# An encoder block on eight cores: the pooled branch's input products placed inside the last head of each sequence, with new buffers

## The edit

The u products leave the u stage, which is gone. In the last head of each sequence, `u_unit` stands where the other heads have `unit`: the first half of u's columns for tile i in step i of `pass1`, the second half for tile t in step t of `pass2`. Their banks are `ps_unit`, and ScalarE alone empties them (`u_evac`). So that they have somewhere to go, u lies in six pieces over buffers that the last head doesn't need any more at that time. The last head's late y work goes into the first eight steps of the pool stage. The weights for u take the place of `wqk` (first half, loaded in step 9 of head 2's `pass2`) and a new `wub` (second half, at the start of the last head); `wmx` and the first two `wza` are loaded in steps 4, 8 and 12 of the last head's `pass2`; half of `wout` goes into `wog`. As `wqk` and `wog` are used, the next sequence's `wqk` is loaded at the start of the output stage and its `wog` after that stage.

```diff
 # TensorE
+            def u_unit(sq, j):
+                hf, t = j // NT, j % NT
+                n = sq * 2 * NT + j
+                if j == 0:
+                    e.wait_ge(wua_ld, 16 * (sq + 1))
+                    e.wait_ge(a_un, (sq + 1) * NH * NU)
+                if j == NT:
+                    e.wait_ge(wub_ld, 16 * (sq + 1))
+                if j >= 2:
+                    e.wait_ge(a_ut, n - 1)
+                w_ = (wua, wub)[hf]
+                mm(ps_unit[j % 2], [(xT[:, c, t * 128:(t + 1) * 128], w_[:, c, :]) for c in range(8)]).then_inc(p_ut, 1)
...
                     if h + 1 < NH:
                         unit(H + 1, i)
+                    else:
+                        u_unit(sq, i)
...
                     if h + 1 < NH:
                         unit(H + 1, NT + t)
+                    else:
+                        u_unit(sq, NT + t)
                     y_slot(H, t)
...
             def second(sq):
-                e.wait_ge(wu_ld, 16 * (sq + 1))
                 e.wait_ge(a_b, n_b(sq, NH - 1, True, NT - 1) + 1)
                 e.wait_ge(v_sp, 2 * NT * (H + 1))
-                for t in range(NT):
-                    n = sq * NT + t
-                    for hf in range(2):
-                        if t >= 2:
-                            e.wait_ge(a_ut if hf == 0 else v_ut, n - 1)
-                        mm(ps_ut[(t % 2) * 2 + hf], [(xT[:, c, t * 128:(t + 1) * 128], wu[:, c, hf * 512:(hf + 1) * 512])
-                                                      for c in range(8)]).then_inc(p_ut, 1)
-                    y_slot(H, NT + t)
-                for k in range(2 * NT, NSL):
-                    y_slot(H, k)
                 e.wait_ge(v_h, NT * (H + 1))
-                e.wait_ge(a_ut, (sq + 1) * NT)
-                e.wait_ge(v_ut, (sq + 1) * NT)
+                e.wait_ge(a_ut, (sq + 1) * 2 * NT)
...
                         e.wait_ge(v_ya, 2 * u)
+                        if u - sq * 4 * NG < NSL - NT:
+                            y_slot(H, NT + u - sq * 4 * NG)
 # ScalarE
+            def u_evac(sq, j):
+                hf, t = j // NT, j % NT
+                n = sq * 2 * NT + j
+                e.wait_ge(p_ut, n + 1)
+                if hf == 1 and 7 <= t < 15:
+                    e.wait_ge(v_ks, n_pp(sq * NH + NH - 1, True, min(2 * (t - 7) + 1, NT - 2)) + 1)
+                e.copy(u_at(hf, t), ps_unit[j % 2]).then_inc(a_ut, 1)
...
             def second(sq):
-                for t in range(NT):
-                    n = sq * NT + t
-                    e.wait_ge(p_ut, 2 * n + 1)
-                    if t == 0:
-                        e.wait_ge(v_sp, 2 * NT * (H + 1))
-                    e.copy(utok[:, t, 0:512], ps_ut[(t % 2) * 2]).then_inc(a_ut, 1)
 # VectorE
             def second(sq):
-                for t in range(NT):
-                    n = sq * NT + t
-                    y_evac(H, NT + t)
-                    y_tile(H, NT + t)
-                    e.wait_ge(p_ut, 2 * n + 2)
-                    e.tensor_copy(utok[:, t, 512:1024], ps_ut[(t % 2) * 2 + 1]).then_inc(v_ut, 1)
...
                         e.tensor_copy(plT[:, u % 2, 1, :], ps_nb).then_inc(v_pl, 1)
+                        k = NT + u - sq * 4 * NG
+                        if k < NSL + 1:
+                            y_evac(H, k)
+                            y_tile(H, k)
 # GpSimd
-                    if t in W_AT and h < NH - 1 and H + 2 < NSEQ * NH:
+                    if t in W_AT and h < NH - 2:
                         load_wqk(H + 2, W_AT.index(t))
+                    if t == W_AT[0] and h == NH - 2:
+                        e.wait_ge(p_un, (H + 1) * NU + Q_LAST)
+                        e.dma_start(out=wua[:, :, :], in_=rows(win_d, 0, 512)).then_inc(wua_ld, 16)
+                    if h == NH - 1 and t in (4, 8, 12):
+                        if t == 4:
+                            e.dma_start(out=wmx[:, :, :], in_=rows(wmix_d, 0, 256)).then_inc(wmx_ld, 16)
+                        else:
+                            p = t // 4 - 2
+                            e.dma_start(out=wza[p][:, :, :], in_=rows(win_d, 1024 + p * 256, 256)).then_inc(wza_ld[p], 16)
...
                 for oc in range(2):
                     load_w3(sq, oc)
+                e.dma_start(out=wog[:, :, :], in_=rows(wout_d, 512, 512)).then_inc(wo_ld[1], 16)
                 e.wait_ge(p_mx, 8 * NG * (sq + 1))
                 e.wait_ge(v_ya, 8 * NG * (sq + 1))
-                e.dma_start(out=wout[:, :, :], in_=rows(wout_d, 0, 1024)).then_inc(wo_ld, 16)
+                e.dma_start(out=wout0[:, :, :], in_=rows(wout_d, 0, 512)).then_inc(wo_ld[0], 16)
...
                 if more:
+                    e.wait_ge(p_f2, (sq + 1) * 8 * NG)
+                    load_wqk((sq + 1) * NH, 0)
+                    load_wqk((sq + 1) * NH, 1)
                     x_root(sq + 1, 0)
...
                     e.wait_ge(p_o, sq * NT)
+                    load_wog(H0)
...
+                    if h == NH - 1:
+                        e.wait_ge(p_num, NT * H)
+                        e.dma_start(out=wub[:, :, :], in_=rows(win_d, 512, 512)).then_inc(wub_ld, 16)
...
-                    if h == NH - 1:
-                        e.dma_start(out=wu[:, :, :], in_=rows(win_d, 0, 1024)).then_inc(wu_ld, 16)
                     pass2(sq, h)
                     e.wait_ge(p_b, n_b(sq, h, True, NT - 1) + 1)
-                    if H + 1 < NSEQ * NH:
+                    if h + 1 < NH:
                         load_wog(H + 1)
```

More of the change, by code:

```diff
@@ L177, in build @@
         with contextlib.ExitStack() as st:
[L178 to L182, removed]
+            pad(st, "padc0", 8224)
+            u_kt = tile(st, "u_kt", [8, 512], BF16)
+            pad(st, "padc1", 20544 - 16416)
+            wza1 = tile(st, "wza1", [8, 256], BF16)
+            wza0 = tile(st, "wza0", [8, 256], BF16)
+            pad(st, "padc2", 28768 - 28736)
             wmx = tile(st, "wmx", [8, 256], BF16)
@@ L185, in build, with u_at, ya_at, wout_at @@
             sz = tile(st, "sz", [2, 512])
-        with contextlib.ExitStack() as st:
-            pad(st, "padd0", 16 * S)
+            pad(st, "padc3", 41088 - 41056)
+            u_qp = tile(st, "u_qp", [8, 512], BF16)
+            pad(st, "padc4", 49312 - 49280)
+            ya_0 = tile(st, "ya_0", [4, S], BF16)
+            wub = tile(st, "wub", [8, 512], BF16)
+            u_q0 = tile(st, "u_q0", [8, 512], BF16)
+        with contextlib.ExitStack() as st:
+            pad(st, "padc5", 65696)
+            ya_4 = tile(st, "ya_4", [2, S], BF16)
+        with contextlib.ExitStack() as st:
+            pad(st, "padc6", 100000)
+            u_dg = tile(st, "u_dg", [7, 512], BF16)
+        with contextlib.ExitStack() as st:
+            pad(st, "padd0", 8224)
             mgT = tile(st, "mgT", [8, S], BF16)
-            pad(st, "padd1", 160)
+            pad(st, "padd1", 96)
+            wout0 = tile(st, "wout0", [8, 512], BF16)
+        with contextlib.ExitStack() as st:
+            pad(st, "padd2", 82080)
             w3 = tile(st, "w3", [2, 4, 8, 128], BF16)
-            wout = tile(st, "wout", [8, 1024], BF16)
             tA = tile(st, "tA", [2, 512]); tB = tile(st, "tB", [2, 512])
         with contextlib.ExitStack() as st:
-            pad(st, "pade", 32 * S + 160)
+            pad(st, "pade", 82080)
             xre = tile(st, "xre", [2, 1024])
             yo = tile(st, "yo", [2, 1024])
+        wza = (wza0, wza1)
+        wua = wqk
+        def u_at(hf, t):
+            if hf == 0:
+                return (u_qp if t < 8 else u_q0)[:, t % 8, :]
+            if t < 7:
+                return u_dg[:, t, :]
+            if t < 15:
+                return u_kt[:, t - 7, :]
+            return vtok.rearrange("p a b -> p (a b)")[:, 0:512]
+        def ya_at(oc, gc):
+            if oc < 4:
+                return ya_0[:, oc, gc]
+            if oc < 6:
+                return ya_4[:, oc - 4, gc]
+            return wqk.rearrange("p a b -> p (a b)")[:, (oc - 6) * S + gc.start:(oc - 6) * S + gc.stop]
+        def wout_at(c, hf):
+            return (wout0 if hf == 0 else wog)[:, c, :]
         def bank(name, n=512):
@@ L533, in second @@
                                 e.wait_ge(a_za, 2 * (u - 1) + oh + 1)
[L534 removed]
+                            mm((ps_b, ps_u0)[oh], [(wza[p % 2][:, c, oh * 128:(oh + 1) * 128], xT[:, c, gc]) for c in range(8)]).then_inc(p_za, 1)
                         if u == sq * 4 * NG:
```

48 lines of the change are left out of this document (24 added, 24 removed).

## The program it belongs to

```python
h = rms_norm(x, norm_pre_g)
u_a, z_a, q, k, v, o, z_b, gates, g_a, g_b = split(h @ w_in)
# branch A: pooling over windows of 2, 4, 8 and 16 tokens, one window for each group of 256 channels
pooled = multiscale_pool(u_a)                 # window mean minus the token
mixed  = einsum('bsgc,gcd->bsgd', pooled, pool_mix_w)
y_a    = mixed * pool_scale * silu(z_a)
# branch B: mLSTM matrix memory, 4 heads of 256, chunks of 128 tokens, one scan in each direction
q, k   = silu(centred_depthwise_conv([q, k], width 5))
hb     = rms(h_forward + h_backward);  y_b = hb * sigmoid(o) * silu(z_b)
# merge and output
merged = sigmoid(g_a + b0) * (y_a @ w_proj_pool) + sigmoid(g_b + b1) * (y_b @ w_proj_mlstm)
out    = x + rms_norm(merged @ w_out)
```

## Baseline

| | us |
|---|---|
| three runs, median | 1999.78 |
| three runs, lowest and highest | 1996.33, 2277.09 |
| the profiled execution, its own time | 1998.8 |
| its span on the slowest core (core 2) | 1997.4 |
| spans of the eight cores | 1973.1 to 1997.4 |
| TensorE's matmuls busy on core 2 | 1792.4 (90%) |
| VectorE, ScalarE, GpSimd busy | 915.8, 750.0, 497.3 |

### Profiler output for the unedited kernel

How to read it: one execution, slowest core, us unless ns; L and a number is a source line. 1 busy time by engine, 2 the same in 40 slices (tenths; PEclk the granted TensorE clock), 3 DMA queues, 4 the chain that set the end, 5 groups by cost and what they waited for, 6 DMA issues and landing times.

```text
span 1997.4 us, 34252 instructions; the slowest of 8 cores (1973.1 to 1997.4 us)
## 1 busy us (share of the span) xinstructions
PE 1792.4 (90%) x10105; PEld 947.1 (47%) x10290; DVE 915.8 (46%) x2421; ACT 750.0 (38%) x1623; POOL 497.3 (25%) x687
## 2 busy tenths in 40 slices
PE   3889999997899999998779999999878999999965
PEld 2435555554444544444334556565544454444422
DVE  3436757574652411112761675766647242111122
ACT  4545555553322312112435555555433132211122
POOL 2102213030220123233760030302213010332245
PEclk9999999995899999999999999999769999999999
DMA  9120302111340643341752012110120244432245
GB/s 225 43 32 1 44 12 32 24 22 22 54 54 1 64 64 29 35 42 66 237 205 32 1 22 33 23 22 12 22 43 1 32 48 60 43 38 26 22 148 190
DMA packets 138337, 106.19 MB, mean 53 GB/s; under 512 B 70064, under 2 KB 121392, under 8 KB 138032
## 3 DMA queue, kind: packets, MB, share of 16 engines
q0 software_dynamic: 123760, 51.42, 22.2%
q1 hardware_dynamic: 14400, 52.57, 7.8%
HBM read 138.62 MB, written 16.78 MB: 78 GB/s over the span
## 4 chain that ended last, share of the span: by engine, by line
PE 75%; DVE 8%; issue 7%; POOL 4%; DMA 4%; ACT 2%; DVEq 1%; POOLq 0%; SPq 0%; ACTq 0%
PE ps_u L305 28%; PE ps_b L305 20%; PE ps_n L305 11%; PE ps_s L305 5%; PE ps_p L305 5%; PE ps_y L305 3%; DMA xin<-x 3%; POOL yo L1168 2%; DVE yo L1029 2%; DVE diag L811 1%; PE ps_n L527 1%; PE ps_s L401 1%; DVE ksc L863 1%; POOL rso L1163 1%; ACT tmp L596 1%
## 5 line engine op out<-in xcount | busy, mean ns | idle before, releaser
L305 PE MATMUL ps_u<-xT,wqk 128*128 128x512 bf16 x984 | 238.6, 385 | 9.8 <-DMA wqk<-w_in 3.9
L305 PE MATMUL ps_b<-wog,xT 128*128 128x512 bf16 x990 | 239.2, 382 | 2.6 <-issue 1.1
L1146 POOL TENSOR_TENSOR mgT<-tA,tB 128x512 bf16<-128x512 f32 x64 | 80.8, 1263 | 324.6 <-DVE tB L1018 324.6
L305 PE MATMUL ps_u<-qkpre,diag 128*128 128x512 bf16 x612 | 150.9, 378 | 6.2 <-ACT qkt L596 4.8
L1110 POOL TENSOR_SCALAR cbf<-cst,gx 128x512 bf16<-128x512 f32 x120 | 83.7, 697 | 292.6 <-DVE cst L881 264.3
L305 PEld LDWEIGHTS ps_u<-xT,wqk 128*128 128x128 bf16 x1024 | 96.9, 99 | 109.3 <-issue 16.3
L305 PEld LDWEIGHTS ps_b<-wog,xT 128*128 128x128 bf16 x1024 | 96.2, 98 | 102.4 <-issue 3.3
L881 DVE SCALAR_TENSOR_TENSOR cst<-cst,gx,ps_p 128x512 f32<-128x512 f32 x168 | 125.6, 747 | 13.3 <-DVE ktok L936 2.8
L624 ACT CAST qkpre<-ps_u 128x512 bf16<-128x512 f32 x128 | 74.8, 586 | 145.8 <-PE ps_u L305 143.7
L936 DVE COPY ktok<-ps_s 128x256 bf16<-128x256 bf16 x128 | 37.2, 291 | 189.5 <-PE ps_s L401 188.3
L305 PE MATMUL ps_b<-wv,xT 128*128 128x256 bf16 x768 | 124.0, 315 | 0.0
(11 more groups left out here) (190 smaller groups left out, 3399.3 us busy)
## 6 DMA issues: line engine op xcount, KB each, us to landing
xin<-x SPq DMA_DIRECT2D x32, 512.0 KB, 6.9
xre<-x SPq DMA_DIRECT2D x32, 512.0 KB, 4.4
y<-yo SPq DMA_DIRECT2D x32, 512.0 KB, 2.9
wqk<-w_in POOLq DMA_DIRECT2D x16, 512.0 KB, 7.5
wog<-w_in POOLq DMA_DIRECT2D x16, 512.0 KB, 8.8
w<-w_in POOLq DMA_DIRECT2D x32, 256.0 KB, 5.1
wv<-w_in POOLq DMA_DIRECT2D x8, 512.0 KB, 7.9
wu<-w_in POOLq DMA_DIRECT2D x2, 2048.0 KB, 15.8
```

What stands on the lines that cost most here:

```text
L305: ins = e.matmul(out, l, r, start=(i == 0), stop=(i == n - 1))
L1146: e.tensor_tensor(mgT[:, oc, g * 512:(g + 1) * 512], tA[:, k, :], tB[:, k, :], ALU.add).then_inc(g_mg, 1)
```

## Measured

Change in run time: -5.0%.

The changed kernel takes 1897.84 us (median of 4 runs, 1895.54 to 1899.08) against 1998.05 us (median of 4, 1994.02 to 2277.09): a ratio of 0.9504, with a 95% interval of 0.9483 to 0.9524. The forecast was 1897 us. Its profiled execution took 1895.54 us. In some executions all four cores of one die show a lower mean clock (0.816 to 0.828 in one of 2203.37 us in run 5) and take longer, as the one of 2277.09 us here; the ratios leave these out.

The account below looks back on a forecast made before the run. The slowest core sets the time: its last heads have idle and slow-clock time, then a pure TensorE u stage. Core 2: 1997.4 - 107.2 + 1.4 + 1.5 = 1893.1; core 0's later 1895.3 gave 1897 us, range 1886 to 1908.

Parts of the forecast that it names:

- The clock, on which most hung: Last head's filled passes: both run at granted clock 1.00, as head 2's do; the first pass had 0.54 before.
- (a): Last head: half clock stays; 1988 us if only in the first pass (2%), 2131 us with the second too (2%).
- (b): Last head: the fuller work draws the clock to a mean of some 0.8, 30 us more a sequence, 1957 us; 2%.
- The first pass: Last head's first pass, filled with u groups: 48.9 us, taken from head 2's 48.80 with two corrections; 59.0 before.
- The 1.6 us for the four C units: First pass: four of head 2's 16 units have 5 products and become 8; cost 1.6 us, between 0.4 and 2.6.
- The second pass and the border: Last head's filled second pass takes 72.4 us, then 0.9 us wait before the pool stage's first pooling.
- Rival (c): Last head's second pass: the chain from numerators to h adds to the u group, 15 us more a sequence, 1927 us; 4%.
- The pool stage: Late y work moved here: 12 transposes cost 0.7 us a sequence on TensorE, VectorE's part nothing; stage some 79.5 us.
- Rival (d): Pool and output stages: moved y work or late `wqk` load costs its upper bound, 1920 us; 5%.
- (e): Last head: u groups wait for late `wub` or `wua` loads, 10 us in each sequence, 1917 us; 2%.
- The late `wqk`: Start of the output stage: the next sequence's 1 MB load competes with x loads; 1.5 us, bounds nothing and 8.5.
- Which core is last: Whole kernel: core 0 at 1895.3 us ends later than core 2 at 1893.1, the slowest before.

Follow-up runs that it names:

- run 5: The changed kernel measured again, unchanged, against the kernel before: ratio 0.9516; its text compares six traces with the late `wqk` load and two without.
- Run 3: The changed kernel with u's first half in the second pass, its second half in a separate stage, the first pass unfilled: 1969.84 us, ratio 0.9879.
- run 1: The kernel before, u stage kept, plus 16 groups of 8 unread products in each last head's first pass: 1982.56 us, ratio 0.9938.
- run 4: The changed kernel with ScalarE's copy of the u group ahead of `tmp` in the last head's second pass: 1914.9 us, ratio 0.9612.
- Run 7: The changed kernel with the output stage starting per token group and the first two z_a groups ahead of the pooling: 1893.3 us, ratio 0.9498.
- run 2: The changed kernel with only u's first half moved, the second half a stage of its own behind the last head: 1927.76 us, ratio 0.9667.

## Review

### Why the prediction was right, and where it was not

**The clock, on which most hung: right.** Both filled passes run at 1.00, and the merge stage stayed there. Rivals (a) and (b) fell with that. The rule of the Trainium skill ("TensorE: Matmul & The Clock Gate", section "Seeing it yourself"), by which dense matmuls on several cores of a die are held at 13/16, did not show in these traces, where TensorE is busy for 71.55 of 73 us at 1.00 and no core has a level other than 1.00 and 0.50. That doesn't refute the rule: every core's times count from its own start, so the rows don't show how many cores of a die were dense at the same moment. Run 3 shows that the half clock was real and would have stayed in a pass left thin; run 1 that filling alone removes it.

**The first pass: right.** 48.95 us against 48.9. The 1.6 us for the four C units that become u groups was the middle between 0.4 and 2.6; that the sum fits to 0.1 us is partly luck, as no run measures this term or the 1.5 us for the diagonal matrices by itself.

**The second pass and the border: right.** 73.17 us against 72.4 + 0.9. Single parts were off: the border wait is 0.71 us, its releaser now ScalarE's last copy, and the pass itself 72.5. Rival (c), where the copy stands in the chain to h, needed the copy ahead of `tmp`; run 4 made that and it cost 8.9 us a sequence. I had given it 15, from the thin pass's idle time; even with the copy in the chain it is 8.9.

**The pool stage: right.** 80.40 against 79.73 us on most cores (80.61 against 79.94 on core 2): +0.67 us for the 12 transposes priced at 0.7 (the "some 79.5 us" in the list of signs left that term out). The y work on VectorE is hidden, as core 2's timeline shows: it stands between the copy and the next pooling and no product waits for it. Run 7, which takes the z_a products out of that place, shows that they are the cover: there TensorE waits 1.54 us.

```profile
576.05 0.69 DVE L1049 CAST plT<-ps_n 128x512 bf16<-128x512 f32 x1 [0.39 <-PE ps_n L574]
576.66 0.68 DVE L969 TENSOR_TENSOR ybT<-ps_y,mgh 128x512 bf16<-128x512 bf16 x1
577.26 0.48 DVE L980 SCALAR_TENSOR_TENSOR yb<-hst,rsh,gst 128x256 bf16<-128x256 f32 x1
```

Rival (d) fell with it, and so did (e): between 453 and 575 us the only wait of TensorE that isn't its own issue is 0.59 us for `sp`.

**The late `wqk`: mis-sized.** I took 1.5 us between 0 and 8.5; it is -0.2 us on core 2, and 0.2 us in the mean of the traces named in run 5, which the spread of the cores covers.

**Which core is last: wrong.** The step put core 0 at 1895.3 us and called that "the later one". It measured 1883.8 us, and core 2, forecast at 1893.1, was the slowest at 1894.1. What failed is the assumption that all but the last head stays per core as it was. Core 0 reaches its first last head at 445.45 us, where it was 452.32, 6.9 us earlier, over lines that the change doesn't touch. Its first x tile came at 24.37 instead of 27.48 us, of which 2.0 us are left at its first q product; of the other 4.8 us, 3.1 are the wait for head 1's `wqk` in head 0's first pass. A further 3.7 us it gained in the last output stage. TensorE's timeline on core 0, before and after:

```profile
27.48 1.01 PE L315 MATMUL ps_u<-identb,xn 128*128 128x128 bf16 x8 [27.48 <-DVE xn L792]
...
125.62 2.77 PE L305 MATMUL ps_u<-xT,wqk 128*128 128x512 bf16 x8 [3.40 <-DMA wqk<-w_in]
```

```profile
24.37 1.01 PE L356 MATMUL ps_u<-identb,xn 128*128 128x128 bf16 x8 [24.37 <-DVE xn L846]
...
120.46 1.89 PE L346 MATMUL ps_u<-xT,wqk 128*128 128x512 bf16 x8 [0.27 <-DMA wqk<-w_in]
...
445.45 1.04 PE L346 MATMUL ps_b<-wv,xT 128*128 128x256 bf16 x8
```

These waits were 0 to 4.6 us in the first sequence, before and after; in the second they were 0 on every core before and up to 2.5 after, up to 4.4 in run 5. Which core they hit, and how early x arrives, changes from execution to execution. With the half clock's spread gone (up to 15 us a pass), this smaller one sets who is last. That the total came out within 1 us rests in part on this: +2.43 us not forecast on core 2, against 1.5 forecast and not found, and small terms of both signs.

**Left open.** What makes the wait for head 1's `wqk` come and go in the second sequence. It looks as if the change brought it, as no core had it there before, but run 1, the kernel before with its loads untouched, has it on three cores, here core 0:

```profile
1083.88 1.89 PE L305 MATMUL ps_u<-xT,wqk 128*128 128x512 bf16 x8 [2.44 <-DMA wqk<-w_in]
```

And two versions with the change, runs 2 and 4, have it on none. So it belongs to the execution, not to the change; its cause is not known.

### What to carry to other kernels

Where the granted clock of a stage is under 1.00, count it as a second kind of slack: independent matmul work put there is partly paid by the clock, and a stage with both slacks, idle time and clock, is worth more than a denser one (3.3% against 1.2% here). Take the price of a filled step from a stage that already has such a filling, and work out ahead what stands between engines: each hop counts, and the filler's evacuation must stand behind the chain's own operations. Before a large load is moved, look up the DMA share of the place and what its issue holds up: in one stretch 1 MB was free, in another it cost 3 us.

### What the runs showed of the hardware that was not expected

Work whose result nobody reads made the kernel 0.6% faster (0.9938, 0.9905 to 0.9970): the same pass went from up to 59.0 to 48.95 us with 128 products more in it. Two hops between engines took 0.31 and 0.26 us beside operations of 0.48 us. And two loads of `wqk` issued on GpSimd's queue, 1 MB together, took over 11 us until the product that needs them could start (1035.63 to 1046.85), with the DMA engines at a share of 1.10 and only 142 GB/s moved, where the x loads before had moved 325 GB/s at 0.88.
